# Backward-direction decay operands of a chunked scan: from one GpSimd product to eight ScalarE scaled copies a chunk

### Which function is being tuned?

```python
def segsum(a):
    t = a.shape[-1]
    cs = jnp.cumsum(a, axis=-1)
    seg = cs[..., :, None] - cs[..., None, :]
    mask = jnp.tril(jnp.ones((t, t), dtype=bool))
    return jnp.where(mask, seg, -jnp.inf)

def ssd_chunked(xdt, adt, bm, cm):
    ...
    a_cs = jnp.cumsum(a, axis=-1)
    decay_in = jnp.exp(segsum(a))
    cb = jnp.einsum('bclgn,bcsgn->bgcls', cq, bq)
    y_diag = jnp.einsum('bgcls,bgrcls,bcsgrp->bclgrp', cb, decay_in, x)
    decay_st = jnp.exp(a_cs[..., -1:] - a_cs)
    states = jnp.einsum('bcsgn,bgrcs,bcsgrp->bcgrpn', bq, decay_st, x)
    ...
    y_off = jnp.einsum('bclgn,bcgrpn,bgrcl->bclgrp', cq, prev, jnp.exp(a_cs))
    return (y_diag + y_off).reshape(b, s, g * r * p)

y_f = ssd_chunked(xs * dt_f, dt_f * a_f, bm, cm)
y_b = flip(ssd_chunked(flip(xs * dt_b), flip(dt_b * a_b), flip(bm), flip(cm)))
```

### What does the change do?

`Yb` is made on ScalarE as eight activations, each a copy of the mask TL times one head's decay, in two halves of four heads with a semaphore step each; a half waits only for the matmul that read the same half before. Chunks 0 and 1 are made in steps 4 and 11 of the backward walk, chunk 2 ahead of the forward loop, and chunk ci + 3 at the end of ScalarE's part of step ci. GpSimd keeps its other work (the sum of the rotary embedding, two memsets, a load).

```diff
@@ pe_seg
         pe.wait_ge(yf_ok.s, yf_ok.at(ci))
-        pe.wait_ge(yb_ok.s, yb_ok.at(ci))
+        pe.wait_ge(yb_ok.s, yb_ok.at(2 * ci + hg))
@@ ScalarE
+    def act_yb(ci, hg):
+
+        if ci > 0:
+            act.wait_ge(seg_mm.s, seg_mm.at(2 * ci - 2 + hg))
+        for h in range(4 * hg, 4 * hg + 4):
+            ins = act.activation(out=Yb[:, h, :], in_=c.TL, func=AF.Copy, scale=aaw[:, 1, ci, h:h + 1])
+        ins.then_inc(yb_ok.s, 1)
+
@@ act_prog
             act.activation(out=Hbb[:, ci - 1, :], in_=Hb[:], func=AF.Copy)._wait_ge(st_h.s, st_h.at(k)).then_inc(hbb_ok.s, 1)
+            if k in (4, 11):
+                act_yb(k // 11, 0); act_yb(k // 11, 1)
...
         act_z(0)
+        act_yb(2, 0); act_yb(2, 1)
         for ci in range(16):
...
             act_finish(ci)
             for e in fsteps[ci][1:]:
                 act_ent(e)
+            if ci + 3 < 16:
+                act_yb(ci + 3, 0); act_yb(ci + 3, 1)
@@ GpSimd
-    def pool_yb(ci):
-        if ci > 0:
-            pool.wait_ge(seg_mm.s, seg_mm.at(2 * ci - 1))
-        pool.tensor_tensor(out=Yb[:], in0=c.TL.unsqueeze(1).to_broadcast([128, 8, 128]), in1=bc3(aaw[:, 1, ci, :], 8, 128), op=ALU.mult).then_inc(yb_ok.s, 1)
-
@@ pool_prog
-        pool_yb(0)
         for k in range(15):
             for e in bsteps[k]:
                 pool_ent(e)
-            if k == 11:
-                pool_yb(1)
...
         for ci in range(16):
-            if ci + 2 < 16:
-                pool_yb(ci + 2)
             for e in fsteps[ci]:
                 pool_ent(e)
```

More of the change, by code:

```diff
@@ L1427, in ssd @@
     c.older = [s.close(n) for s, n in ((p_ev, len(pev_n)), (rcos, 8), (rsin, 8), (roped, 8), (xw_ok, 31), (st_h, 31), (hbb_ok, 16),
-                                           (hfb_ok, 17), (hf_z, 1), (dm_ok, 8), (yf_ok, 16), (yb_ok, 16), (seg_mm, 32), (eb_ok, 32), (cb_mm, 16), (cbm_ok, 32), (wm, 32),
+                                           (hfb_ok, 17), (hf_z, 1), (dm_ok, 8), (yf_ok, 16), (yb_ok, 32), (seg_mm, 32), (eb_ok, 32), (cb_mm, 16), (cbm_ok, 32), (wm, 32),
                                            (xd, 16), (yd_mm, 16), (y1_ok, 16), (y2_ok, 16), (ysum, 16), (gsq, 34), (eps_ok, 1), (gln, 17), (grs, 17),
```

### Where does the old version spend its time?

One profiled execution on the slowest core, in us unless ns is written; L12 is line 12 of the kernel. 1 busy time (PEld: TensorE's weight loads), 2 busy tenths in 40 slices (PEclk: granted clock), 3 DMA queues, 4 the chain that ended last, 5 costly groups with the idle time before them and its releaser, 6 DMA issues.

```text
span 1862.8 us, 26572 instructions; the slowest of 8 cores (1845.3 to 1862.8 us)
## 1 busy us (share of the span) xinstructions
PE 1689.9 (91%) x9747; PEld 739.0 (40%) x9747; DVE 958.7 (51%) x1294; ACT 1046.3 (56%) x1413; POOL 160.4 (9%) x180
## 2 busy tenths in 40 slices
PE   5998899787777599999999999998989999999998
PEld 1665555334333222232222222233664444444443
DVE  2233468648987524544554334237545553455544
ACT  1345677435644598868888888871334441254411
POOL 0100010111111000000000000000003330022200
PEclk8999999899988799989999999998999999999999
DMA  9955171221000381121110000007449993387712
GB/s 266 182 162 175 18 97 12 67 72 39 26 21 21 106 219 46 49 88 37 55 46 1 1 1 1 1 24 207 148 88 107 118 109 84 113 80 74 73 68 91
DMA packets 180509, 148.74 MB, mean 80 GB/s; under 512 B 112417, under 2 KB 160161, under 8 KB 179874
## 3 DMA queue, kind: packets, MB, share of 16 engines
q0 software_dynamic: 118608, 40.92, 20.0%
q1 hardware_dynamic: 59698, 104.03, 17.7%
q10 hardware_dynamic: 2080, 2.10, 0.4%
HBM read 160.14 MB, written 27.79 MB: 101 GB/s over the span
## 4 chain that ended last, share of the span: by engine, by line
PE 76%; DVE 10%; issue 5%; ACT 5%; DMA 2%; SPq 1%; POOL 0%; DVEq 0%; ACTq 0%; POOLq 0%
PE ps L1599 13%; PE ps L2029 8%; PE ps L2010 8%; PE ps L1573 8%; PE ps L2018 8%; PE ps L151 5%; PE ps L1605 4%; PE ps L440 4%; PE ps L1800 3%; PE ps L993 3%; DVE adas L1662 2%; PE ps L418 1%; PE ps L402 1%; DMA wab<-w_ada 1%; PE ps L1540 1%
## 5 line engine op out<-in xcount | busy, mean ns | idle before, releaser
L1643 ACT ACTIVATE PT<-ps 128x1024 bf16<-128x1024 f32 x512 | 501.3, 1020 | 96.7 <-PE ps L1573 78.1
L1599 PE MATMUL ps<-PT,vA 128*128 128x512 bf16 x1024 | 315.5, 388 | 6.7 <-DVE o L1688 6.6
L1573 PE MATMUL ps<-qT,kT 64*128 64x512 bf16 x1024 | 202.0, 392 | 5.8 <-DVE y L1399 4.4
L2010 PE MATMUL ps<-h2T,wgb 128*128 128x512 bf16 (+1 forms) x880 | 163.4, 337 | 1.3 <-DVEq L65 1.1
L2029 PE MATMUL ps<-wfob,actT 128*128 128x512 bf16 x704 | 156.3, 386 | 7.5 <-DVE actT L2080 7.5
L2018 PE MATMUL ps<-h2T,wub 128*128 128x512 bf16 x704 | 159.1, 379 | 1.4 <-DMA wub<-w_ffn_in 1.4
L1573 PEld LDWEIGHTS ps<-qT,kT 64*128 64x128 bf16 x1024 | 49.3, 93 | 186.3 <-issue 186.1
L2010 PEld LDWEIGHTS ps<-h2T,wgb 128*128 128x128 bf16 x880 | 76.2, 97 | 90.2 <-issue 2.8
L2050 ACT ACTIVATE facc<-facc 128x1024 f32<-128x1024 f32 x44 | 46.5, 1057 | 116.5 <-DVE facc L2069 116.5
L1599 PEld LDWEIGHTS ps<-PT,vA 128*128 128x128 bf16 x1024 | 59.7, 98 | 128.0 <-issue 128.0
L2029 PEld LDWEIGHTS ps<-wfob,actT 128*128 128x128 bf16 x704 | 69.7, 99 | 94.1 <-issue 13.8
(11 more groups left out here) (332 smaller groups left out, 2465.9 us busy)
## 6 DMA issues: line engine op xcount, KB each, us to landing
xt<-x SPq DMA_DIRECT2D x48, 512.0 KB, 6.0
wab<-w_ada SPq DMA_DIRECT2D x22, 1024.0 KB, 17.0
wgb<-w_ffn_in POOLq DMA_DIRECT2D x44, 256.0 KB, 4.8
wub<-w_ffn_in POOLq DMA_DIRECT2D x44, 256.0 KB, 5.6
x1s<-x1t SPq DMA_DIRECT2D x16, 512.0 KB, 6.2
xr<-x1s SPq DMA_DIRECT2D x16, 512.0 KB, 3.5
out<-ot SPq DMA_DIRECT2D x16, 512.0 KB
wfob<-w_ffn_out POOLq DMA_DIRECT2D x22, 256.0 KB, 6.5
```

The source lines that it names most:

```text
L1573: ins = pe.matmul(pb[2 * (n % 2) + sub][:, :], lhsT=kT[prt, h, kt * 128:(kt + 1) * 128], rhs=qT[prt, h, qg * 512:(qg + 1) * 512], start=Tr ...
L1599: pe.matmul(bank(sub, u)[:, :], lhsT=vA[:, kt, h * 128:(h + 1) * 128], rhs=PT[i % NPT][:, sub * 512:(sub + 1) * 512], start=kt == 0, stop= ...
L1643: act.activation(out=PT[i % NPT][:], in_=ps[:, b:b + 1024], func=AF.Exp, scale=0.125)._wait_ge(sc_ok.s, sc_ok.at(n)).then_inc(pt_ok.s, 1)
L2010: ins = pe.matmul(pb[k % 2][:, 0:r1 - r0], lhsT=wgb[wj][:, kc, :], rhs=h2T[:, kc, t0 - 1 + r0:t0 - 1 + r1], start=kc == 0, stop=kc == 7)
```

### How fast was the old version?

| | before |
|---|---|
| median of 3 runs | 1867.15 us (1867.09 to 1868.26) |
| the profiled execution | 1863.89 us, span of its slowest core 1862.8 us |
| busy share of the span: TensorE, ScalarE, VectorE, GpSimd | 91%, 56%, 51%, 9% |
| window 480 to 500 us: TensorE, VectorE, ScalarE, GpSimd busy | 14.91, 19.11, 13.13, 5.11 us |
| window 560 to 580 us: the same | 14.29, 12.69, 7.85, 1.89 us |
| `Yb` on GpSimd, 16 times | 1885 / 1896 / 2873 ns (min, median, max), from 333.9 to 598.4 us |

### What happened to the run time?

Change in run time: +0.38%.

The change made the kernel slower: the ratio of its times to those of the kernel before is 1.0038 (95% interval 1.0027 to 1.0050), or 7.1 us on 1867.15. The profiled execution took 1878.34 us, against 1863.89 before. These two lie 14.5 us apart, twice the 7.1 us of the ratio, so a size read from the profiles is that of one execution each. (Plain medians of all executions, 1878.85 and 1868.26 us, include some that were disturbed on a whole die; the ratios here leave those out.)

The account below looks back on a forecast made before the run. It took the selective scan to be bound by a chain alternating every chunk between VectorE, TensorE and ScalarE. Gain 8 us less 4 us for copies saves 4 to 5 us: 1862.5 us, range 1855 to 1870.

Parts of the forecast that it names:

- The gain: Selective scan: TensorE's 3.3 us wait for GpSimd's Yb ends and VectorE instructions beside it are no longer stretched; 8 us gained.
- the 6.1 us added up: Stretched VectorE instructions on the scan's chain: two stok, two sums y, one Hf; 5 us of it counted.
- The length of a copy: ScalarE's activations in the scan: 0.30 us for one 128x128 copy, about 2.2 us for a chunk's eight with overlap.
- Room on ScalarE: ScalarE has 3.18 us idle behind gst in a scan chunk, so the eight copies fit.
- The price of the copies: First four copies wanted at once: 0.2 us delay in 14 chunks, 3 us, plus 1 us for three chunks ahead.
- The other way: Copies don't overlap and follow a projection copy: each chunk loses 0.9 us, 13 us against 8 gained, 1872 us; slower 0.20.

### Why was the prediction wrong?

It forecast 1862.5 us, from 8 us gained less 4 us for the copies. Measured was a ratio of 1.0038, 7.1 us slower. Point by point:

- **The gain: right in size, in part by luck.** The prediction counted 8 us for the end of one wait of 3.3 us and of stretched VectorE instructions. With GpSimd's product left out after the first chunk, and nothing in its place, the kernel took 0.9954 of the time before, 8.6 us less. The product of the state with its decay, `Hf`, then took 687 ns in the mean, against 1361 ns beside GpSimd's product. But the terms were not all this product's: the two long `stok` pairs, 1.8 of the 6.1 us added up, ran beside GpSimd's rope sum (494.41 to 495.73 us in the trace, the product began at 496.13), which the change keeps, and one such pair still takes 1.88 us. On the other side, one long `Hf` was counted where core 7 has six of 2.38 us. The Trainium skill, "GPSIMD Engine Reference", section "1. Specifications", says that GpSimd shares its SBUF interfaces with VectorE and contends with VectorE instructions that have two SBUF inputs. The trace agrees: `Hf` has two, and the four `y<-ps,EC` that met the product on core 7, whose first input is in PSUM, took 674 to 678 ns, about what they take elsewhere.

- **The length of a copy: nearly right.** The prediction estimated 0.30 us each and 2.2 us for eight; one takes 386 ns, eight take 2.43 us, four take 1.27 us. The Trainium skill, "ScalarE: Activation LUTs", section "What ACT_TABLE_LOAD costs", gives 186 ns, 93 ns for a pointer operand and 0.833 ns an element, and an overlap of 93 ns: an estimate of 386 ns for one copy and 2.43 us for eight. The trace agrees.

- **Room on ScalarE: right, and beside the point.** ScalarE waits behind the copies for TensorE (3.02 us in the chunk at 487 us). With only the second four copies of each chunk made, the forward scan from chunk 1 on took 205.5 us, against 204.4 with none.

- **The price of the copies: wrong, and this is the step that failed.** The prediction priced a delay of 0.2 us in each of 14 chunks and 1 us for the chunks ahead of the loop, 4 us in all. The measured price is 0.84%, 15.7 us: the change's 1.0038 less the 0.9954 without the product. Two errors of size lie in it, and a term that was left out, which the next point takes up.

  The first half is awaited for longer than that. `Yb` is a single buffer, and the four first copies of a chunk are made right before TensorE's matmul reads them, behind everything that ScalarE does at the end of a step: the copies for chunk ci + 3 end step ci, and the matmul that wants them comes early in step ci + 1. The prediction saw that they are wanted at once, but took the delay from one chunk. GpSimd, with little else to do, began 13 of its 16 products as soon as TensorE's last read of the buffer allowed it. With the first four copies left out of all chunks but the first, the ratio is 0.9984, which is 10.1 us better than the change; on core 7 TensorE's waits for the copies fall from 12.4 to 2.4 us, and those for both operands of that matmul from 17.3 to 12.1 us.

  And the delay isn't even over the chunks. With chunks 0 to 3 given back to GpSimd the kernel is level with the one before (0.9993); with only these four on ScalarE it is 1.0031. If the gain of 0.46% is shared evenly by the 16 chunks, which is an estimate, the copies of these four cost about 8 us and those of the other twelve about 5. In the backward walk the copies of chunk 0 stand ahead of the eviction of a projection, `kraw`, which came 1.8 us later, and TensorE's matmul on it, which had not waited before, waited up to 1.7 us; the walk took 98.4 us instead of 94.6 in the mean of the cores (96.9 to 98.4 in all four programs with copies in the walk, 94.0 to 95.9 in the four without). In chunk 3 they stand behind an eviction, and TensorE waited 2.29 us instead of 1.69. The prediction looked at one chunk of the loop and carried it to all.

- **What it left out: the clock.** A term for TensorE's own speed was missing. Take the scan from ScalarE's first copy of a state in the backward walk to the first exponential of the attention, in the profiled executions. There TensorE's idle time is 80.7 us in the mean of the cores with the change, 78.5 before and 71.8 without the product: the new waits took up what the freed VectorE had given back, and ScalarE's stalls of 2.9 us in that profile are in it. Its busy time is 235.0 us with the change, 227.9 before and 226.6 without the product, for the same matmuls. So of the price against the kernel without the product, about half (8.4 of 17.3 us in these executions) is matmuls that took longer. In chunk 3 of core 7 a wait of 2.29 us is followed by matmul pairs of 1.62 and 1.91 us at a granted clock of 0.50, where after 1.69 us they took 1.10 and 1.02. With that wait filled by matmuls of no use, the pairs took 1.10 and 1.02 us, and the scan of the profiled execution was 9.1 us shorter; the time went to 1.0024 (1.0002 to 1.0047), which does not settle how much of the loss the clock is. The cores of one execution show it without added work: with only the first four chunks on ScalarE, the same wait of 2.29 us was followed by the full clock on three cores, which passed chunks 1 to 5 in 49.9 to 50.2 us (51.8 in the kernel before), and by half the clock on four, which took 53.9 to 59.2.

- **The other way was named.** The prediction's strongest way to be slower was copies that don't overlap and stand behind a projection copy as well, so that each chunk loses 0.9 us on its first half, 1872 us. The copies do overlap, by 93 ns each, and the delay is uneven, so its sum comes near the measured time partly by luck; but copies that keep TensorE waiting for a first half, behind an eviction in chunk 3, is what came. The chance of a slower kernel was put at 0.20.

The main cause, then: the work moved from an engine that finished it early to one that finishes it just as it is wanted. The change gains 8.6 us by freeing VectorE and loses 15.7 us, because TensorE waits for the first four copies, above all in the first chunks and the backward walk, and because its clock falls to half behind such waits more often than before; in the profiled executions the two parts are about equal. Not settled are the clock's share in the measured times, what decides on which cores it falls, and whether the longer program makes ScalarE's unexplained stalls near 450 us more frequent; on the cores without one, chunks 1 to 5 are slower as well (56.5 against 51.7 us on core 7).

### What carries over to other kernels?

When work moves to an engine with idle time, ask when its result is wanted, not whether it fits: an idle engine that is in order finishes late if the work stands behind that step's last instruction. A single buffer sets the true lead of a "three chunks ahead" to whatever lies between its last read and its next one. Read the first steps of a pipeline on their own, since there the slack that a loop chunk shows isn't there. And price a new wait of the matmul engine with the clock that may fall behind it: here that cost about as much as the waiting (8.4 and 8.9 us).

### What was not expected of the hardware?

- Behind one TensorE wait of 2.29 us (1.69 before the change), the same matmuls ran at 1.2 GHz in place of 2.4 on seven of eight cores, and at 2.4 on the eighth. With only the first four chunks' copies on ScalarE the same wait was followed by the low clock on four cores and by the full clock on three. Over the scan the same matmuls were busy 7.1 us longer. Four extra matmuls in the wait kept the clock up on all eight cores, and the scan of that profile was 9.1 us shorter in spite of them.
- One GpSimd product of 1.9 us stretched VectorE instructions with two inputs in SBUF that met it: `Hf` from 0.69 to 2.38 us, the sum `y` from 0.69 to 2.06 us. Giving the product up made the kernel 8.6 us faster.
